# Two fused transformer blocks on one core: order of ScalarE and VectorE steps, and the end's residual sums on TensorE

## The chip, the core and the metric

The kernel runs as one program on one core of a Trainium2 chip. The core has five engines that run side by side, each with its own instruction queue worked off in order: TensorE (PE in the profile; PEld is its weight load), VectorE (DVE), ScalarE (ACT), GpSimd (POOL) and SyncE (SP), which here issues all DMAs. They meet only in semaphores. The metric is the device time of one execution, in microseconds; lower is better.

## The reference, cut to what matters

All is float32, with a sequence of 1024 tokens and a model width of 1024. The first block is an RMS norm, a projection, windowed attention over 128-token blocks, a bidirectional gated delta rule with four heads, an output projection and a squared-ReLU feed-forward part. The second is a hybrid layer of three mixers with gates. The places that the change touches compute this:

```
# gated delta rule, per direction and chunk (first block)
qk = einsum("bnhcd,bnhsd->bnhcs", q, k) * decay          # query products
decay = exp(where(causal, gc[..., :, None] - gc[..., None, :], -inf))
t_mat = triangular_solve(eye + a_mat, eye)
...
o = _rmsnorm(o_fwd + o_bwd, norm_w) * silu(z)
h = h + concatenate([attn, gdn], -1) @ w_out
h = h + square(relu(hn @ w_ffn_in)) @ w_ffn_out
...
# end of the second block
out = einsum('bsd,de->bse', merged, w_out)
return x + rms_norm(out, g_post)
```

## The kernel before, in words

Tensors lie feature-major: 128 features on the partitions, 1024 tokens in two halves of 512. A float32 product of the bulk kind is made as three products of split operands: `whi`/`wlo` (ScalarE copy, GpSimd subtraction) split a weight tile, and pairs such as `x1h`/`x1l` or `yah`/`yal` and `zh`/`zlo` split activations; lines 617, 619 and 621 are its three matmuls.

The stages are P1 (input projection, up to about 300 us), P2 (chunked delta rule and attention, about 300 to 580 us), P3 (output projection, about 580 to 672 us), the feed-forward part up to about 1270 us, the second block's projection, its mixers, and P5 (branch and output products, from about 2100 us).

The order of the work is not written out by hand. Every step is added to a `Plan` with an engine, a rank and, where wanted, a list `behind` of steps of the same engine that must come first. `rehearse` runs each step against a cost model, `settle` simulates all five queues (lines 242 to 314) and takes on each engine the step that can start first, lower rank first among equals. What comes out is one fixed list of steps per engine, which is then emitted. A change of a rank or of a `behind` so changes the order of the lists from its place on. On the chip, each engine works its list off strictly in order, and waits at each step for the semaphores of what the step needs.

Steps that matter here. In P2, direction d and chunk step i have: `gcl`, `bel`, `kkl` (row and matrix loads, SyncE), `dd` (VectorE), `ebx` (d, i), two kinds of exponentials on ScalarE (lines 1102 to 1109), `sc` and `tex` (scalings at 2069 to 2072, spread at 2047, GpSimd), `qk` (query products, TensorE, line 687) and its copy out of the bank, `qkc` (line 1094), then three levels of triangular inversion `la`, `lb`, `lx` (lines 739, 732, 719) with `lp`, `lt` (VectorE) and `ltt` (ScalarE). `qk`, `la`, `lb` and `lx` share a ring of three PSUM banks, so a later one waits for the copy of an earlier one. `qkc` for i > 0 writes where stage P1 had its data and therefore waits for the DMAs `z_out` (2) and (3) that save it. The chain over chunks is `cR`, `cT` (line 687), `cn` (ScalarE), `co` (784, 785), `cO` (1524), `ckd`, `cs`. The last four steps of a direction also norm the output: `gsq` (1134), `gs` (794), `gr` (964, 966), `gn` (1540).

At the end of P2, `zm` (h, j) (VectorE, 1591) multiplies the normed output of half h by the gate, `zh` and `zlo` split it, `yah` (1159) and `yal` (1362) split the attention output. P3 starts with half 1 and needs all of them. `ws` (i, c) (VectorE, lines 1717 to 1730) are four sums of weight halves of feed-forward pair i; they need only the pair's weights, loaded at 562 us. `evd` (b) empties the bank of bulk job b; jobs 46 to 61 are P3's.

At the end of the kernel, `osum` (1) (lines 943 and 946) sums the squares over the partitions into bank 7, `or` (1) takes the reciprocal root, and for each of the eight tiles m: `og` (VectorE, 2004) scales the tile in place, `ofd` (VectorE, 2008) for even m or `ofp` (GpSimd, 2136) for odd m adds the residual `M.xr`, and `o1` (SyncE) writes 256 KB to the output. All DMA issues carry the line of one helper, L2146, and most ScalarE copies that of another, L960.

Of the kernel before, what the change touches and what calls it, by code (L numbers as in the profile page):

```python
# [18 lines left out]
TOP = len(LEVELS) - 1  # L19
# [15 lines left out]
PIECES = [(qb, 0, 128 * qb + 128) for qb in range(4)] + [(qb, *k) for qb in range(4, 8) for k in ((512, 128 * qb + 128), (0, 512))]  # L35
WHOLE, TWOS = 34, 15
LAST = 31 + WHOLE
FIRST_UNIT = 224 + 7 * TWOS + 7 * TWOS % 2
TWO_TURNS = (0, 1, 2, 3, 5, 4, 6)
TWO_BANKS = (2, 3, 4, 5, 6, 7)  # L40
# [139 lines left out]
class Plan:  # L180
# [26 lines left out]
    def done(self, name, *key):  # L207
        if self.value is None:
            return name, key
        return self.sems[self.group(name, key)], self.value[name, key]  # L210
# [389 lines left out]
def tensor_engine(e, q, K):  # L600
    M, B, p = K.mem, K.bulk, K.plan
    C, banks, done, part, tick = M.C, M.banks, p.done, p.part, p.tick
# [338 lines left out]
    def osum(h):  # L941
        q.wait_ge(done("oac", h, 6 if h else 7), done("or", 0) if h else done("qd", TWOS - 1, 6))
        last = e.matmul(banks[7][:, :], ones, M.acc5[h][:, :], start=True, stop=h == 0)
        if h:
            q.wait_ge(done("osq", 1, 7))
            last = e.matmul(banks[7][:, :], ones, M.sqr5[15 % 3][:, :], start=False, stop=True)
        last.then_inc(*tick("osum", h))

    return dict(mp=mp, mm=mm, nsum=nsum, bt=bt, ksum=ksum, ktr=ktr, vtr=vtr, vatr=vatr, gtr=gtr, gcum=gcum, gt2=gt2, kkb=kkb, qk=qk,
                la=la, lb=lb, lx=lx, cR=cR, cT=cT, co=co, ckd=ckd, gs=gs, aqk=aqk, atr=atr, apv=apv, fsum=fsum, fa=fa, fb=fb, n1=n1, n2=n2, vt=vt, pm=pm,  # L950
                sl=sl, st=st, sv=sv, gp=gp, osum=osum)


def scalar_engine(e, q, K):
# [364 lines left out]
    def orr(h):  # L1319
# [2 lines left out]
        q.wait_ge(part("or", (h,), 1))  # L1322
        e.activation(banks[7][:, :] if h else M.rb5[0][:, :], M.rb5[h][:, :], ACT.Exp, scale=-0.5).then_inc(*tick("or", h))

    return {"whi": whi, "sq1": sq1, "nr": nr, "x1h": x1h, "ev": ev, "btc": btc, "cw": cw, "silu": silu, "sqk": sqk, "kr": kr, "ktc": ktc, "vtc": vtc,
            "vatc": vatc, "vsilu": vsilu, "gb": gb, "ge": ge, "gf": gf, "kkc": kkc, "lex": lex, "qkc": qkc, "ebx": ebx, "ltt": ltt, "cn": cn, "gsq": gsq, "gq": gq, "zs": zs, "gr": gr, "ae": ae,
            "atc": atc, "yah": yah, "zh": zh, "hsq": hsq, "hsq2": hsq2, "fr": fr, "x2h": x2h, "th": th, "fe": fe, "fsq": fsq, "xh": xh, "f1": f1, "vh": vh, "na": na, "nc": nc, "x3h": x3h, "mask": mask,
            "vc": vc, "qh": qh, "qe": qe, "se": se, "sx": sx, "stc": stc, "bs": bs, "bh": bh, "gsig": gsig, "mh": mh, "osq": osq, "or": orr}


def vector_engine(e, q, K):
# [809 lines left out]
def sync_engine(e, q, K):  # L2141
# [288 lines left out]
        start(K.out[:, :, 0:512], M.xr[:, :, :], "o0")  # L2430

    def o1(m):
        q.wait_ge(done("ofp" if m % 2 else "ofd", 1, m))
        start(K.out[:, m, 512:1024], M.xr[:, m, :], "o1", m)

    return dict(wp=wp, wpre=wpre, wpair=wpair, wb=wb, xl=xl, hst=hst, ho=ho, hx2=hx2, c0=c0, c1=c1, x=x, rows=rows, hb=hb, oh=oh, wload=wload, b3=b3, gT_out=gT_out, qa_out=qa_out, z_out=z_out, kk_out=kk_out, kk_in=kk_in, gS=gS, inv_out=inv_out, inv_in=inv_in, gcl=gcl, bel=bel, kkl=kkl, qk_out=qk_out, qk_in=qk_in, abias=abias,
# [7 lines left out]
class Kernel:  # L2444
# [320 lines left out]
SIGNALS = {  # L2765
    "bulk_pe": "mp mm", "first_pe": "nsum ksum ktr vtr vatr gtr gcum gt2 bt kkb",
    "prep_pe": "qk la lb lx", "chain_pe": "cR cT co ckd", "gnorm_pe": "gs", "attn_pe": "aqk atr apv", "ffnorm_pe": "fsum n1 n2", "hidden_pe": "fa", "out_pe": "fb",
    "two_pe": "gp", "stick_pe": "sl st sv vt pm", "outnorm_pe": "osum",
    "weights_act": "whi", "first_act": "sq1 nr x1h zs btc cw silu sqk kr ktc vtc vatc vsilu gb ge gf kkc lex", "evac_act": "ev",
    "prep_act": "qkc ebx ltt", "chain_act": "cn", "gnorm_act": "gsq gr", "attn_act": "ae atc",  # L2770
# [55 lines left out]
def first_layer(p, K):  # L2826

    B = K.bulk
# [66 lines left out]
    for i in range(8):  # L2895
        for d in range(2):
            r = 4 + i / 8
            add("sp", "inv_in", d, i, rank=r)
            add("pool", "tex", d, i, rank=r - 1)
            add("sp", "gcl", d, i, rank=r)  # L2900
            add("sp", "bel", d, i, rank=r)
            add("dve", "dd", d, i, rank=r)
            add("act", "ebx", d, i, rank=r)
            add("pool", "sc", d, i, rank=r)
            add("dve", "a1", d, i, rank=r)
            before = [("lx", (d, i - 2, TOP))] if i >= 2 else [("lb", (0, 0, TOP)), ("lb", (1, 0, TOP))] if i else []
            add("sp", "kkl", d, i, rank=r)
            add("dve", "a2", d, i, rank=r)
            if i < 4:
                add("pe", "qk", d, i, rank=r, ring="prep", frees=[("qkc", (d, i))], behind=before)  # L2910
                add("act", "qkc", d, i, rank=r)
                add("sp", "qk_out", d, i, rank=r)
            else:
                add("sp", "qk_in", d, i, rank=r)
            add("dve", "qkm", d, i, rank=r)
            for l in range(len(LEVELS)):
                add("pe", "la", d, i, l, rank=r, ring="prep", frees=[("lp", (d, i, l))])
                add("dve", "lp", d, i, l, rank=r)
                add("pe", "lb", d, i, l, rank=r, ring="prep", frees=[("lt", (d, i, l))])
                add("dve", "lt", d, i, l, rank=r)  # L2920
                add("pe", "lx", d, i, l, rank=r, ring="prep", frees=[("ltt", (d, i, l))])
                add("act", "ltt", d, i, l, rank=r)
            if i:
                add("pe", "cR", d, i, rank=2, ring="chain", frees=[("cr", (d, i))], behind=[("co", (d, i - 1))])
                add("dve", "cr", d, i, rank=2)
            add("pe", "cT", d, i, rank=2, ring="chain", frees=[("cn", (d, i))])
            add("act", "cn", d, i, rank=2)
            add("pe", "co", d, i, rank=2, ring="chain", frees=[("cO", (d, i))], behind=[("co", (1 - d, 7 - i))] if i >= 4 else ())
            add("dve", "cO", d, i, rank=2)
            if i < 7:  # L2930
                if i:
                    add("pool", "csc", d, i, rank=2)
                add("pe", "ckd", d, i, rank=2, ring="chain", frees=[("cs", (d, i))], behind=[("co", (d, i))])
                add("dve", "cs", d, i, rank=2)
            if i >= 4:
                add("act", "gsq", d, i, rank=3)
                add("pe", "gs", d, i, rank=3, ring="chain", frees=[("gr", (d, i))])
                add("act", "gr", d, i, rank=3)
                add("dve", "gn", d, i, rank=3)
# [25 lines left out]
    for h in range(2):  # L2965
        for j in range(4):
            add("sp", "zl", h, j, rank=4 - h)
            add("sp", "ya", h, j, rank=4 - h)
            add("dve", "zm", h, j, rank=4 - h)
            add("act", "zh", h, j, rank=4 - h)  # L2970
            add("pool", "zlo", h, j, rank=4 - h)
            add("act", "yah", h, j, rank=4 - h)
            add("dve", "yal", h, j, rank=4 - h)
        for g in range(4):
            add("sp", "hx", g, h, rank=6 - h)
# [25 lines left out]
    for i in range(16):  # L3001
        for x in range(2):
            add("sp", "wpair", i, x, rank=2)
        for c in (3, 2, 1, 4):
            add("dve", "ws", i, c, rank=0.7 if i < 2 else 1.7)
        add("act", "fe", i, rank=1)
        add("dve", "fu2", i, rank=1)
        add("dve", "fu3", i, rank=1)
        add("dve", "fu4", i, rank=1)
        for t, name in ((0, "fc11"), (6, "fc22"), (2, "fc21"), (3, "fc12")):  # L3010
            add("dve", name, i, rank=0.5 if i < 2 and t == 2 else 1)
            add("act", "fsq", i, t, rank=0.6 if i < 2 else 1.5)
        add("dve", "ft3", i, rank=0.6 if i < 2 else 2.5)
        add("dve", "ft2", i, rank=0.6 if i < 2 else 2.5)
        add("pool", "ft1", i, rank=0.6 if i < 2 else 2.5)
        add("pool", "ft4", i, rank=0.6 if i < 2 else 2.5)
        was = []
        for t in STORED:
            add("sp", "hst", i, t, rank=3, behind=was)
            was = [("hst", (i, t))]  # L3020
# [39 lines left out]
def second_layer(p, K):  # L3060
# [65 lines left out]
    for h in range(2):  # L3126
        add("sp", "xr", h)
        for m in range(8):
            for br in (1, 2):
                add("dve", "macc", h, m, br, rank=2)  # L3130
            add("act", "mh", h, m, rank=2)
            add("pool", "ml", h, m, rank=2)
            add("act", "osq", h, m, rank=0.5 if h and m == 7 else 3)
            if h == 0 or m < 7:
                add("dve", "oac", h, m, rank=3)
        add("pe", "osum", h, rank=1)
        add("act", "or", h, rank=1)
        for m in range(8):
            add("dve", "og", h, m, rank=8 if h == 0 else 1, behind=[] if h else [("macc", (1, 7, 2))])
            add("pool" if h and m % 2 else "dve", "ofp" if h and m % 2 else "ofd", h, m, rank=8 if h == 0 else 1)  # L3140
            if h:
                add("sp", "o1", m, rank=1)
    add("sp", "o0")
# [189 lines left out]
```

## Time and profile before

| | us |
|---|---|
| median of 2 timed runs | 2361.67 |
| the two runs | 2360.87 and 2362.47 |
| the profiled execution, own time | 2359.35 |
| its span, first to last instruction | 2357.5 |
| TensorE busy | 2277.7 |
| VectorE busy | 1591.2 |
| ScalarE busy | 1105.6 |
| GpSimd busy | 1097.8 |
| mean granted TensorE clock | 0.992 |

The profile is one execution. Its start times are microseconds from the span's start. A timeline row gives start, duration, engine, line, operation, the names of what it writes and reads, their shapes, how many such instructions were merged, and in brackets how long the engine idled before it and what ended that.

### The profile page before, as it was taken

How to read it: one execution, taken by the hardware profiler on the slowest of the kernel's cores; microseconds unless marked ns; L12 is line 12 of the kernel's file. 1: busy time of each engine (PE TensorE's matmuls, PEld its weight loads, DVE VectorE, ACT ScalarE, POOL GpSimd, SP SyncE). 2: the span in 40 equal slices, each digit the busy share in tenths (PEclk: the TensorE clock that was granted, in tenths of full speed). 3: DMA queues.
4: the chain of work that ended last, by engine and by line, in shares of the span. 5: the costliest groups of instructions: out<-in, count | busy, mean ns of one | idle time of the engine just before them, and what ended most of it. 6: DMA issues, size and time to landing. Idle time of an engine off the chain costs nothing.

```text
span 2357.5 us, 32339 instructions
## 1 busy us (share of the span) xinstructions
PE 2277.7 (97%) x11939; PEld 1800.3 (76%) x11939; DVE 1591.2 (67%) x2156; ACT 1105.6 (47%) x1960; POOL 1097.8 (47%) x690
## 2 busy tenths in 40 slices
PE   8999978998989999999999999999999999999997
PEld 6778866666877888888887777677678788888885
DVE  7864367676578655498648868878978665545746
ACT  5653245565255555544545546555523332225652
POOL 2212266663345766656777311111114675556764
PEclk9999999999999999999999999999999999999999
DMA  4113343325214544675552411111023432238554
GB/s 160 45 45 96 111 142 85 87 68 190 102 54 166 186 158 158 212 228 175 162 157 88 139 37 45 37 45 50 32 85 114 154 121 107 107 129 295 191 170 143
DMA packets 148265, 287.44 MB, mean 122 GB/s; under 512 B 27107, under 2 KB 39651, under 8 KB 148108
## 3 DMA queue, kind: packets, MB, share of 16 engines
q1 hardware_dynamic: 148108, 285.38, 36.4%
q8 instruction: 95, 1.56, 0.3%
q14 instruction: 62, 0.51, 0.1%
HBM read 206.86 MB, written 78.46 MB: 121 GB/s over the span
## 4 chain that ended last, share of the span: by engine, by line
PE 79%; DVE 9%; issue 4%; DMA 3%; POOL 2%; ACT 2%; SPq 1%; POOLq 0%; DVEq 0%; ACTq 0%
PE bank L617 12%; PE bank L621 12%; PE bank L619 12%; PE bank L840 10%; PE bank L838 10%; PE bank L836 10%; PE bank L927 2%; PE bank L687 2%; PE bank L901 2%; PE bank L914 2%; DVE t L1362 1%; ACT t L960 1%; POOL t L2021 1%; DMA g_scr<-t 1%; DVE t L1353 1%
## 5 line engine op out<-in xcount | busy, mean ns | idle before, releaser
L2021 POOL TENSOR_TENSOR t<-t,t 128x512 fp32r<-128x512 f32 (+1 forms) x494 | 817.2, 1665 | 1075.1 <-ACT t L960 1059.5
L960 ACT ACTIVATE t<-t 128x512 fp32r<-128x512 f32 (+1 forms) x688 | 449.5, 677 | 672.5 <-PE bank L840 250.7
L617 PE MATMUL bank<-t,t 128*128 128x512 f32 x1360 | 551.0, 405 | 7.9 <-ACT t L960 7.7
L621 PE MATMUL bank<-t,t 128*128 128x512 f32 x1360 | 532.2, 391 | 1.8 <-DVE t L1362 1.3
L619 PE MATMUL bank<-t,t 128*128 128x512 f32 x1360 | 531.5, 391 | 0.0
L836 PE MATMUL bank<-t,t 128*128 128x512 f32 x1316 | 514.0, 391 | 9.9 <-DVE t L1741 8.3
L838 PE MATMUL bank<-t,t 128*128 128x512 f32 x1316 | 513.3, 390 | 1.6 <-POOL t L2021 1.6
L840 PE MATMUL bank<-t,t 128*128 128x512 f32 x1316 | 513.2, 390 | 1.5 <-DVE t L1362 1.5
L617 PEld LDWEIGHTS bank<-t,t 128*128 128x128 f32 x1360 | 256.3, 188 | 73.3 <-issue 21.9
L621 PEld LDWEIGHTS bank<-t,t 128*128 128x128 f32 x1360 | 255.9, 188 | 58.9 <-DVE t L1362 2.2
L619 PEld LDWEIGHTS bank<-t,t 128*128 128x128 f32 x1360 | 256.5, 189 | 54.6 <-issue 4.8
L836 PEld LDWEIGHTS bank<-t,t 128*128 128x128 f32 x1316 | 247.5, 188 | 62.9 <-DVE t L1741 8.7
L838 PEld LDWEIGHTS bank<-t,t 128*128 128x128 f32 x1316 | 247.5, 188 | 55.3 <-POOL t L2021 3.7
L840 PEld LDWEIGHTS bank<-t,t 128*128 128x128 f32 x1316 | 247.5, 188 | 54.5 <-DVE t L1362 3.6
L960 ACT ACTIVATE t<-bank 128x512 f32<-128x512 f32 (+3 forms) x267 | 150.1, 579 | 212.6 <-PE bank L914 49.7
L1362 DVE TENSOR_TENSOR t<-t,t 128x512 fp32r<-128x512 f32 x192 | 181.9, 962 | 76.0 <-ACT t L960 75.4
L1971 DVE TENSOR_TENSOR t<-t,bank 128x512 f32<-128x512 f32 x105 | 70.3, 682 | 104.7 <-PE bank L840 103.9
L1897 DVE TENSOR_TENSOR_SCAN t<-t,t 128x512 f32<-128x512 f32 (+3 forms) x96 | 104.8, 1092 | 3.3
L1353 DVE TENSOR_TENSOR t<-t,t 128x512 f32<-128x512 f32 x55 | 74.9, 1362 | 28.1 <-ACT t L1317 15.2
L1380 DVE SCALAR_TENSOR_TENSOR t<-t,t,t 128x1024 f32<-128x1024 f32 x48 | 76.3, 1594 | 14.5 <-ACT t L960 13.2
L1657 DVE TENSOR_TENSOR t<-t,bank 128x512 f32<-128x512 f32 x48 | 32.9, 686 | 61.5 <-PE bank L621 55.2
L687 PEld LDWEIGHTS bank<-t,t 128*128 128x128 f32 x416 | 53.8, 202 | 10.7 <-ACT t L960 5.3
(244 smaller groups left out, 2738.3 us busy)
## 6 DMA issues: line engine op xcount, KB each, us to landing
t<-in_w SPq DMA_DIRECT2D x87, 512.0 KB, 3.4
hid_scr<-t SPq DMA_DIRECT2D x112, 256.0 KB, 2.3
t<-hid_scr SPq DMA_DIRECT2D x112, 256.0 KB, 2.8
t<-in_wf SPq DMA_DIRECT2D x80, 256.0 KB, 3.4
t<-in_wf SPq DMA_DIRECT2D x36, 512.0 KB, 3.9
g_scr<-t SPq DMA_DIRECT2D x36, 512.0 KB, 3.0
t<-g_scr SPq DMA_DIRECT2D x72, 256.0 KB, 3.5
t<-in_wo SPq DMA_DIRECT2D x24, 512.0 KB, 3.4
```

What stands on the lines that cost most here:

```text
L617: e.matmul(ps[:, :], hi[:, w, :], XH[:, x, hs], start=k == 0, stop=False)
L619: e.matmul(ps[:, :], lo[:, w, :], XH[:, x, hs], start=False, stop=False)
L621: last = e.matmul(ps[:, :], hi[:, w, :], XL[:, x, hs], start=False, stop=k == j.nk - 1)
L687: last = e.matmul(ps[:, 128 * j:128 * j + 128], a(j), b(j), start=True, stop=True)
L836: e.matmul(ps, hi, XH, start=start, stop=False)
L838: e.matmul(ps, lo, XH, start=False, stop=False)
L840: return e.matmul(ps, hi, XL, start=False, stop=stop)
L960: return e.activation(out, in_, ACT.Copy, **kw)
L1353: tt(acc[:, :], acc[:, :], sq[:, :], ALU.add).then_inc(*tick(*name))
L1362: return tt(out, x, high.bitcast(F32), ALU.subtract)
L1897: e.tensor_tensor_scan(x[:, ::-1], one_c.broadcast_to([128, nk]), m_[:, ::-1], 0.0, ALU.mult, ALU.add).then_inc(*tick("ss", a, i, p_))
L2021: return e.tensor_tensor(out, x, high.bitcast(F32), ALU.subtract)
```

## The change

It has four parts. ScalarE's `ebx` (1,1) must come behind `qkc` (0,1) and (0,2) in its queue. `yah` (1, j) must come behind `ltt` (1,7,TOP). The weight sums `ws` (0, c) must come behind `evd` (54). At the end, for m in (0, 2, 4, 6) the residual sum is made on TensorE: `oxr` multiplies the identity with the residual tile into bank 1 + m//2, `oad` adds the identity times the scaled tile, and ScalarE's `oxe` copies the bank into `M.xr`, from where the output DMA takes it. Tiles 1, 3 and 5 stay with GpSimd, and tile 7 goes from GpSimd to VectorE, with a rank behind the scalings.

```diff
+SUMMED = (0, 2, 4, 6)
...
+    def oxr(m):
+
+        q.wait_ge(done("xr", 1), done("ev", B.at["o", 1 + m // 2, 1]))
+        e.matmul(banks[1 + m // 2][:, :], ident, M.xr[:, m, :], start=True, stop=False).then_inc(*tick("oxr", m))
+
+    def oad(m):
+        q.wait_ge(done("og", 1, m))
+        e.matmul(banks[1 + m // 2][:, :], ident, M.OF[:, m, :], start=False, stop=True).then_inc(*tick("oad", m))
...
+    def oxe(m):
+        q.wait_ge(done("oad", m))
+        copy(M.xr[:, m, :], banks[1 + m // 2][:, :]).then_inc(*tick("oxe", m))
...
     def o1(m):
-        q.wait_ge(done("ofp" if m % 2 else "ofd", 1, m))
+        q.wait_ge(done("oxe", m) if m in SUMMED else done("ofp" if m < 7 else "ofd", 1, m))
         start(K.out[:, m, 512:1024], M.xr[:, m, :], "o1", m)
...
-            add("act", "ebx", d, i, rank=r)
+            add("act", "ebx", d, i, rank=r, behind=[("qkc", (0, 1)), ("qkc", (0, 2))] if (d, i) == (1, 1) else ())
...
-            add("act", "yah", h, j, rank=4 - h)
+            add("act", "yah", h, j, rank=4 - h, behind=[("ltt", (1, 7, TOP))] if h else ())
...
-            add("dve", "ws", i, c, rank=0.7 if i < 2 else 1.7)
+            add("dve", "ws", i, c, rank=0.7 if i < 2 else 1.7, behind=[] if i else [("evd", (54,))])
...
             add("dve", "og", h, m, rank=8 if h == 0 else 1, behind=[] if h else [("macc", (1, 7, 2))])
-            add("pool" if h and m % 2 else "dve", "ofp" if h and m % 2 else "ofd", h, m, rank=8 if h == 0 else 1)
+            if h and m in SUMMED:
+                add("pe", "oxr", m, rank=2, behind=[("osum", (1,))])
+                add("pe", "oad", m, rank=1)
+                add("act", "oxe", m, rank=1)
+            else:
+                add("pool" if h and m < 7 else "dve", "ofp" if h and m < 7 else "ofd", h, m, rank=8 if h == 0 else 2)
```

## Rows read from the trace of the kernel before

**Rows 1.** The page, part 1: busy us, share of the span, instructions, by engine.

```profile
PE 2277.7 (97%) x11939; PEld 1800.3 (76%) x11939; DVE 1591.2 (67%) x2156; ACT 1105.6 (47%) x1960; POOL 1097.8 (47%) x690
```

**Rows 2.** Timeline of TensorE, 324 to 332 us.

```profile
324.22 1.09 PE L719 MATMUL bank<-t,t 128*128 128x128 f32 x4 [5.84 <-ACT t L960]
325.10 6.04 PE L687 MATMUL bank<-t,t 128*128 128x128 f32 x32
331.07 0.68 PE L732 MATMUL bank<-t,t 64*64 64x64 f32 x16
```

**Rows 3.** Timeline of TensorE, 574 to 582 us.

```profile
579.67 2.07 PE L794 MATMUL bank<-t,t 128*128 128x512 f32 x2 [4.94 <-ACT t L1134]
```

**Rows 4.** Timeline of ScalarE, 320 to 326 us.

```profile
320.69 0.63 ACT L1106 ACTIVATE t<-t 128x512 f32<-128x512 f32 x1 [2.54 <-DVE t L1423]
321.23 1.26 ACT L1108 ACTIVATE t<-t,t 128x128 f32<-128x128 f32 x4
322.99 1.08 ACT L960 ACTIVATE t<-bank 128x512 f32<-128x512 f32 x2 [0.50 <-DMA z_scr<-t]
325.35 1.14 ACT L960 ACTIVATE t<-bank,t 128x128 f32<-128x128 f32 x4 [1.27 <-PE bank L719]
```

**Rows 5.** The tensor z_scr, 290 to 335 us: its two DMA issues and their landing.

```profile
L2146 SPq DMA_DIRECT2D z_scr<-t x2: 332/441/550, 298.6 to 314.8; - x2
...
DMA to landing us min/median/max: 2.6/5.4/8.1
```

**Rows 6.** Timeline of GpSimd, 319 to 327 us.

```profile
325.31 1.26 POOL L2047 TENSOR_TENSOR t<-t,t 128x512 f32<-128x512 f32 x1 [0.63 <-DVE t L1478]
```

**Rows 7.** Windows: stretch: length, busy by engine, granted clock, DMA share, GB/s.

```profile
326.00:328.00 2.00, 2.00 (x11) 2.00 (x11) 1.43 (x2) 1.44 (x4) 2.00 (x3) 0.50 1.02 342
```

**Rows 8.** Timeline of VectorE, 567 to 588 us.

```profile
567.53 0.68 DVE L1717 TENSOR_TENSOR t<-t,t 128x512 f32<-128x512 f32 x1
568.25 2.73 DVE L1722 TENSOR_TENSOR t<-t 128x512 f32<-128x512 f32 x1
...
575.11 3.24 DVE L1591 TENSOR_TENSOR t<-t,t 128x512 f32<-128x512 f32 x2
578.28 0.68 DVE L1524 TENSOR_TENSOR t<-t,bank 128x512 f32<-128x512 f32 x1
...
585.54 0.68 DVE L1362 TENSOR_TENSOR t<-t,t 128x512 fp32r<-128x512 f32 x1
```

**Rows 9.** Timeline of GpSimd, 567 to 588 us.

```profile
567.78 5.41 POOL L2021 TENSOR_TENSOR t<-t,t 128x1024 fp32r<-128x1024 f32 x2 [12.19 <-ACT t L960]
574.77 2.44 POOL L2021 TENSOR_TENSOR t<-t,t 128x1024 fp32r<-128x1024 f32 x1 [1.57 <-ACT t L960]
```

**Rows 10.** Timeline of ScalarE, 567 to 588 us.

```profile
571.33 0.63 ACT L966 ACTIVATE t<-t 128x512 f32<-128x512 f32 x1
```

**Rows 11.** Timeline of VectorE, 633 to 640 us.

```profile
638.54 0.69 DVE L1606 TENSOR_TENSOR t<-t,bank 128x512 f32<-128x512 f32 x1 [3.37 <-PE bank L621]
```

**Rows 12.** Timeline of all engines, 2335 to 2360 us; SPq is SyncE issuing DMAs.

```profile
2340.99 1.02 PE L943 MATMUL bank<-t,t 128*128 128x512 f32 x2
...
2341.68 0.59 ACT L960 ACTIVATE t<-bank 128x512 f32<-128x512 f32 x1
...
2341.85 1.12 PE L946 MATMUL bank<-t,t 128*128 128x512 f32 x2
...
2344.94 1.41 DVE L2004 SCALAR_TENSOR_TENSOR t<-t,t,bank 128x512 f32<-128x512 f32 x2 [7.20 <-ACT bank L1323]
...
2346.98 7.20 SPq L2146 DMA_DIRECT2D out_y<-t  x8
```

**Rows 13.** The output tensor, 2346.5 to 2358 us: its eight DMAs' time to landing.

```profile
DMA to landing us min/median/max: 2.0/2.0/2.0
```

**Rows 14.** The DMA view, 2345 to 2358 us: GB/s in 40 equal slices.

```profile
GB/s 0 0 0 0 0 0 0 0 113 372 322 0 328 372 246 391 277 6 359 384 252 372 240 44 378 359 252 384 196 63 391 347 6 0 0 0 0 0 0 0
```

**Rows 15.** Windows (columns as in rows 7), 2344 to 2346 us.

```profile
2344.00:2346.00 2.00, 0.00 (x0) 0.00 (x0) 1.06 (x2) 0.88 (x2) 0.00 (x0) 1.00 0.00 0
```

More of the change, by code:

```diff
@@ L947, in osum @@
         last.then_inc(*tick("osum", h))
+    def oxr(m):
[4 more added lines that the diff above has]
+        e.matmul(banks[1 + m // 2][:, :], ident, M.OF[:, m, :], start=False, stop=True).then_inc(*tick("oad", m))
     return dict(mp=mp, mm=mm, nsum=nsum, bt=bt, ksum=ksum, ktr=ktr, vtr=vtr, vatr=vatr, gtr=gtr, gcum=gcum, gt2=gt2, kkb=kkb, qk=qk,
                 la=la, lb=lb, lx=lx, cR=cR, cT=cT, co=co, ckd=ckd, gs=gs, aqk=aqk, atr=atr, apv=apv, fsum=fsum, fa=fa, fb=fb, n1=n1, n2=n2, vt=vt, pm=pm,
-                sl=sl, st=st, sv=sv, gp=gp, osum=osum)
+                sl=sl, st=st, sv=sv, gp=gp, osum=osum, oxr=oxr, oad=oad)
 def scalar_engine(e, q, K):
@@ L1327, in scalar_engine @@
             "atc": atc, "yah": yah, "zh": zh, "hsq": hsq, "hsq2": hsq2, "fr": fr, "x2h": x2h, "th": th, "fe": fe, "fsq": fsq, "xh": xh, "f1": f1, "vh": vh, "na": na, "nc": nc, "x3h": x3h, "mask": mask,
-            "vc": vc, "qh": qh, "qe": qe, "se": se, "sx": sx, "stc": stc, "bs": bs, "bh": bh, "gsig": gsig, "mh": mh, "osq": osq, "or": orr}
+            "vc": vc, "qh": qh, "qe": qe, "se": se, "sx": sx, "stc": stc, "bs": bs, "bh": bh, "gsig": gsig, "mh": mh, "osq": osq, "or": orr, "oxe": oxe}
 def vector_engine(e, q, K):
@@ L2767 @@
     "prep_pe": "qk la lb lx", "chain_pe": "cR cT co ckd", "gnorm_pe": "gs", "attn_pe": "aqk atr apv", "ffnorm_pe": "fsum n1 n2", "hidden_pe": "fa", "out_pe": "fb",
-    "two_pe": "gp", "stick_pe": "sl st sv vt pm", "outnorm_pe": "osum",
+    "two_pe": "gp", "stick_pe": "sl st sv vt pm", "outnorm_pe": "osum oxr oad",
     "weights_act": "whi", "first_act": "sq1 nr x1h zs btc cw silu sqk kr ktc vtc vatc vsilu gb ge gf kkc lex", "evac_act": "ev",
```

2 rows, old and new, of the table SIGNALS are left out of this document.

## The prediction

> **What bounds the kernel now.** I read the page's first part, then TensorE's timeline where it stands still, then the other engines around the places that the diff touches. TensorE is busy 97% of the span [rows 1]: nothing can be won where it runs back to back, only where it stands still. Two of its waits lie at the edited places: one of 5.84 us ahead of 324.22 us, at line 719, on a ScalarE copy [rows 2]; and one of 4.94 us ahead of 579.67 us, at line 794, on ScalarE's square [rows 3]. The third place is the tail, where TensorE has nothing left and the time is that from the last bank to the last output DMA. A wait moved within the long stages costs nothing; one moved at these places goes to the end of the kernel, since the bulk products follow each other in a fixed order.
>
> **Part 1, the copies ahead of the exponentials (`ebx` (1,1) behind `qkc` (0,1), (0,2)).** Nothing is added; ScalarE's order changes. It now runs `ebx` (1,1) from 320.69 to 322.49 us and then idles 0.50 us, and that wait is ended by the z_scr transfer, not by the exponentials [rows 4]. The transfer is `z_out` of head 3: SyncE issues it at 314.8 us, and the slower of the stretch's two landings takes 8.1 us, so it lands at 322.9 [rows 5]. `qkc` waits for it in either order, so the copies still run from 322.99 to 324.07 us, TensorE's transposes (line 719) still start just behind, and the exponentials, 1.8 us long, now begin at 324.0 and end at 325.8. Queued behind them is the scaled copy `ltt` (1,0,2), today at 325.35 [rows 4]: 0.5 us later. Its reader `cT` (1,0) stands at the end of 6.04 us of line 687 products that TensorE has queued [rows 2], and GpSimd's `sc` (1,1) needs the first exponential only at 326.6, behind the engine's spread [rows 6]: both are hidden. SyncE's queue is unchanged up to here, `z_out` stands where it stood. So I take 0. The planner is the unknown: it plans from `ebx` (1,1)'s new place on and may reorder later steps of this latency-bound stage. Bounds: below, the wait vanishes and the next limit is GpSimd's spread (line 2047), which ends at 326.57 [rows 6] while its reader (line 732) starts at 331.07 [rows 2], −4.5 us; above, a reordered step opens one more hole like the present one, 5.8 us plus the half clock behind it. That clock is granted 0.50 between 326 and 328 us [rows 7], the lower level (1.2 GHz), after the engine stood still; some 6 us of work at it costs another 3 us: +9.
>
> **Part 2, the first weight sums put off to `evd` (54), and `yah` (1, j) behind `ltt` (1,7,2).** The four sums `ws` (0, c) stand on VectorE from 567.53 to 574.35 us (lines 1717 to 1730); `gn` (0,7), the `zm` products, the last `cO`, `yal` follow without a pause up to 586.22 [rows 8], and TensorE's first bulk product of the next stage waits for exactly these. Alone a sum takes 0.68 us; the middle two take 2.73 [rows 8], each until GpSimd's 128x1024 subtraction beside it ends (5.41 us for two [rows 9]). So most of the 6.8 us is waiting for GpSimd. Step by step after the change: the Exp of `gr` (0,7) ends at 571.96 [rows 10], some 0.2 earlier with `ltt` ahead of `yah`; `gn` (0,7) must wait until GpSimd's subtraction ends, near 572.7; then `gn`, `zm` (1,0), `zm` (1,1), at some 0.66 each, to 574.7; the last `co` product ends at 574.73 in today's trace, so `cO` runs at 574.7 instead of 578.28: 3.5 us earlier [rows 8]. Now GpSimd's next subtraction, 574.77 to 577.21 [rows 9], which today stands in front of `zm` (1,0), stands in front of `yal` (1,0). It comes at its old time (0.25 us earlier at most, as its weight tile's DMA follows the subtraction before it), and behind it are today 11.45 us up to the end of `yal` (1,3); of these `zm` (1,0), `zm` (1,1) and `cO`, 2.0 us, have moved ahead, while about 0.4 us more of GpSimd's 1.3 us operations comes to stand between VectorE's: 9.85 us. The gain is 2.0 − 0.4 = 1.6; I take −1.5 us, since `zm` (1,1) ends just as GpSimd starts and may lose that race. The hole of 4.94 us itself shrinks by more, but TensorE then only waits for the same operands.
>
> The Trainium skill (SBUF — State Buffer, "SBUF: two separate sides") says that VectorE with two SBUF inputs and GpSimd exclude each other for a whole instruction. The trace agrees, by 2.73 beside 0.68 us [rows 8]. By that rule the put-off sums save less than they occupy, as above; without it the whole chain would move with `cO`, −3.5 us. Both are weighed as cases below.
>
> Where the sums go (near 634 us) VectorE idles up to 3.37 us between evacuations [rows 11], so 4 x 0.68 us is hidden, and their first readers are the weight splits some 40 us later; without that cover it would be +2.8. `yah` (1,0) moves from 569.1 to about 572.3 us on ScalarE; `yal` (1,0) waits for the last `co` anyway: 0. Bounds of the part: −3.5 and +0.5 us.
>
> **Part 3, the tail.** Today VectorE scales eight tiles from 2344.94 us on, two in 1.41 us, so 0.66 us apart and the first done at 2345.69; its own four adds stand between, and GpSimd's last add comes out last. SyncE has issued the eighth output DMA at 2353.85 (2346.98 + 7.20, less the 0.33 of one issue) [rows 12], its landing takes 2.0 us [rows 13] and the span ends 1.65 us behind it. After: eight scalings without adds end at 2350.3. TensorE's four residual products and four end products: the two of `osum` start at 2340.99 and 2341.85, so one takes 0.86 us [rows 12]. The four residual ones fit from 2342.7 to 2346.15, ahead of need by little; the first end product ends at 2347.2, its copy (0.59 us [rows 12]) at 2347.8. The first DMA is thus issued at 2347.83, 0.85 us later than today. The last operands: tile 6 scaled at 2349.65, product to 2350.7, copy to 2351.4; GpSimd's third add between 2350.5 (1.26 us for an operation of this size, [rows 6]) and 2351.5; VectorE's add of tile 7 by 2351.1 to 2352. All eight are issued between 2347.8 and 2352, faster than 256 KB pass: at the 370 to 390 GB/s of full slices [rows 14] one takes 0.69 us. So the transfers queue: 2347.83 + 2.0 + 7 x 0.69 = 2354.66 against 2355.85 today: −1.2 us. Bounds: if transfers overlap, the last issue sets the end, 2351.5 + 2.0 = 2353.5, −2.3; if TensorE falls to the lower clock, products take 1.72 us and the eight end at 2356.5, +0.6 + 2.0 = 2359.1, +3.2. The clock is still 1.00 from 2344 to 2346 us, though TensorE's last product ended at 2343 [rows 12, 15], and now it works on.
>
> **Sum.** 0 − 1.5 − 1.2 = −2.7 us. Against the profiled execution's own 2359.35 us (span 2357.5, 1.85 around it) that is 2356.65. The two timed runs lie 2.3 us above it, median 2361.67; on their footing I predict 2359.0 us. Two per cent is 47 us, about what a measurement of this kernel can tell from no change; no case here comes near.
>
> **Rivals.** (a) *The hole closes.* The copies follow `ebx` (0,1) and TensorE's 5.8 us wait goes, up to GpSimd's spread: −4.5 more, 2354.5. For it: the hole is the longest of the stage, its releaser is inferred, and a wait for several events is put down to the last one only. Against: the releaser row names the transfer [rows 4, 5]. TensorE's clock would then not drop; the Trainium skill (TensorE: Matmul & The Clock Gate, "HAM oscillation — how this bites in real kernels") describes such drops behind waits, and here 0.50 behind the wait agrees [rows 7]. (b) *VectorE's chain moves as a whole*, 3.5 instead of 1.5 us: 2357.0. For it: VectorE is busy without a break until 586.22 [rows 8]. Against: GpSimd's operations do not move with it. (c) *Slower than before:* the new plan sets a transpose on TensorE behind a ScalarE copy that is queued behind an exponential whose row load is late (direction 1, steps 1 to 3, 325 to 400 us). Price +9 for a full hole with its half clock, so 2368.0; it decides from 2.7 us on, a third of such a hole. For it: three-bank ring, in-order queues, operations planned at other durations than they have. Against: with the planner's own durations the copies move by under 1 us there, so little should be reordered.
>
> **Chances.** Forecast 0.50, (a) 0.12, (b) 0.20, (c) 0.18, half of that with a partial hole. The range 2353.5 to 2363.5 takes in the forecast, (a), (b) and small forms of (c). Faster by over 2%: 0.01; within: 0.98; slower: 0.01.
>
> **What would show it.** ScalarE's copies at 323.0 us still behind the z_scr landing and the line 719 wait still near 5.8 us (wrong if under 3). `cO` (1,7) near 574.8, the end of `yal` (1,3) near 584.7 us. In the tail a first output DMA about 0.85 us later and eight transfers back to back, the last landing 1.2 us earlier. Further holes between 325 and 560 us would prove (c).

## The result: 0.3% slower, and the profile after

Twelve runs of the changed kernel have a median of 2369.62 us (2365.40 to 2372.14), eleven of the kernel before, on the same chip, 2360.87 us. The ratio is 1.0033, 95% interval [1.0024, 1.0042]: some 8 us slower. The forecast was 2359.0 us with a range up to 2363.5. The profiled execution has a span of 2364.8 us against 2357.5, and the page's first part hardly differs from [rows 1]:

```profile
PE 2291.7 (97%) x11955; PEld 1807.2 (76%) x11955; DVE 1583.8 (67%) x2153; ACT 1105.1 (47%) x1964; POOL 1091.2 (46%) x689
```

Lines of the changed kernel are 1 to 14 higher than before: L687 is L688, L621 is L622, ScalarE's copy L960 is L970. Other kernels are shifted in their own way. Part 1's own place first. TensorE, 323 to 333 us:

```profile
324.26 1.09 PE L720 MATMUL bank<-t,t 128*128 128x128 f32 x4 [5.88 <-ACT t L970]
325.14 4.85 PE L688 MATMUL bank<-t,t 128*128 128x128 f32 x32
329.92 0.68 PE L733 MATMUL bank<-t,t 64*64 64x64 f32 x16
```

ScalarE, 319 to 328 us:

```profile
323.03 1.08 ACT L970 ACTIVATE t<-bank 128x512 f32<-128x512 f32 x2 [4.70 <-DMA z_scr<-t]
324.00 0.63 ACT L1116 ACTIVATE t<-t 128x512 f32<-128x512 f32 x1
324.52 1.27 ACT L1118 ACTIVATE t<-t,t 128x128 f32<-128x128 f32 x4
325.69 1.13 ACT L970 ACTIVATE t<-bank,t 128x128 f32<-128x128 f32 x4
```

These answer to [rows 2, 4]. The copies start at 323.03 instead of 322.99 us, still released by the z_scr transfer; the exponentials have moved behind them; the hole at the transposes is 5.88 instead of 5.84 us. The line 688 products behind it are done 1.1 us earlier than before (329.99 against 331.14 us), and of that nothing is left one step on: `co` (1,1) ends at 375.2 us in both. So nothing was won or lost here, and this early part of the stage is not where the 8 us are.

They are further on. Windows of the kernel before, 450 to 580 us (columns as in [rows 7]):

```profile
450.00:500.00 50.00, 45.80 (x488) 33.13 (x487) 42.59 (x99) 30.45 (x88) 34.26 (x22) 1.00 0.31 88
500.00:550.00 50.00, 44.64 (x465) 33.88 (x464) 29.01 (x62) 28.90 (x77) 23.10 (x15) 1.00 0.50 168
550.00:580.00 30.00, 21.76 (x197) 16.63 (x196) 20.67 (x26) 17.21 (x35) 14.14 (x8) 0.99 0.24 81
```

The same of the changed kernel:

```profile
450.00:500.00 50.00, 40.78 (x416) 30.22 (x415) 38.72 (x82) 26.73 (x76) 31.43 (x20) 0.91 0.26 76
500.00:550.00 50.00, 49.36 (x490) 37.14 (x489) 29.72 (x63) 28.94 (x71) 21.78 (x15) 0.98 0.37 127
550.00:580.00 30.00, 25.55 (x228) 19.13 (x227) 17.27 (x42) 16.88 (x43) 9.86 (x5) 0.94 0.34 118
```

From 450 to 500 us TensorE does 416 products instead of 488, stands still for 9.2 instead of 4.2 us, and its clock is granted 0.91 instead of 1.00. The work it left out comes in the next two windows, where TensorE is now busy 49.36 of 50 us. The two longest waits of that window, in TensorE's timeline, and what the clock does around them, in windows of 4 us (1.00 is 2.4 GHz, 0.50 is 1.2 GHz, and a figure between is the mean of a window with both):

```profile
480.41 0.46 PE L785 MATMUL bank<-t,t 128*128 128x128 f32 x2 [2.27 <-ACT t L970]
...
495.65 1.11 PE L720 MATMUL bank<-t,t 128*128 128x128 f32 x4 [3.27 <-DVE t L1515]
```

```profile
480.00:484.00 4.00, 3.59 (x20) 3.62 (x21) 1.87 (x5) 4.00 (x15) 0.36 (x1) 0.63 0.01 4
484.00:488.00 4.00, 4.00 (x36) 3.77 (x36) 2.04 (x4) 2.85 (x8) 3.65 (x4) 0.94 0.22 72
...
492.00:496.00 4.00, 0.73 (x13) 0.59 (x10) 3.85 (x3) 0.59 (x2) 4.00 (x2) 0.84 0.44 131
496.00:500.00 4.00, 4.00 (x25) 1.94 (x24) 1.26 (x3) 1.14 (x4) 1.74 (x1) 0.50 0.00 0
```

Both waits have time at the lower level in or behind them (0.63; 0.84 and then 0.50). In the kernel before, all five windows from 480 to 500 us read 1.00, and attention products of blocks 4 to 6 stand between the steps of the chain there. Matching every step of the plan with its instructions in the trace shows which steps moved (end of each, us):

| | before | after | exponentials alone | after, attention early |
|---|---|---|---|---|
| `ao` (4), attention of block 4 | 488.7 | 510.3 | 510.4 | 491.7 |
| `ao` (5) | 526.6 | 542.1 | 542.2 | 524.1 |
| `ao` (7), the last | 565.3 | 585.4 | 586.8 | 565.9 |
| `co` (1,4), the chain | 483.5 | 483.6 | 484.4 | 486.6 |
| `co` (1,5) | 519.8 | 524.5 | 524.5 | 520.7 |
| `co` (1,6) | 550.4 | 552.8 | 552.9 | 550.9 |
| `co` (1,7), its last | 574.7 | 580.9 | 582.2 | 574.9 |
| `yal` (1,3), last operand of job 46 | 586.2 | 591.8 | 595.8 | 586.1 |
| products of job 46 | 589.5 | 596.9 | 600.2 | 589.6 |
| `osum` (1) | 2343.0 | 2352.0 | 2354.4 | 2344.5 |
| end of span behind `osum` (1) | 14.6 | 12.8 | 14.6 | 12.8 |

(The two columns on the right are experiments below.) Attention is 15 to 22 us late from block 4 on, and the chain 6.2 us at `co` (1,7). It does not lose these in one place: it is 4.7 us late at `co` (1,5), behind the waits above, makes that good down to 2.4 us at `co` (1,6), and loses the other 3.8 us in its last step. That step shows what stands in its way. ScalarE, 566 to 577 us, from the last of its exponentials for attention block 7 on (line 1157), and TensorE there:

```profile
568.61 0.20 ACT L1157 ACTIVATE t<-t 128x4 f32<-128x4 f32 x1
569.02 2.00 ACT L970 ACTIVATE t<-t 128x1024 fp32r<-128x1024 f32 x2 [0.21 <-PE bank L786]
570.93 0.61 ACT L1144 ACTIVATE t<-t 128x512 f32<-128x512 f32 x1
571.45 0.58 ACT L970 ACTIVATE t<-bank 128x512 f32<-128x512 f32 x1
```

```profile
571.60 1.13 PE L795 MATMUL bank<-t,t 128*128 128x512 f32 x2 [2.67 <-ACT t L1144]
572.65 0.68 PE L740 MATMUL bank<-t,t 64*64 64x64 f32 x8
```

The exponentials of block 7 (`ae`, twice 2.2 us) run from 564.1 to 568.8 us, two weight copies and a square follow, and only then comes the chain's copy `ltt` (1,7,1), at 571.45 us. TensorE's `lb` (1,7,2) (line 740) needs this copy, and it also stands behind the norm's product (line 795), which waits 2.67 us for the square. In the kernel before, the same exponentials were done at 550.3 us, `ltt` (1,7,1) came at 563.1 and `lb` (1,7,2) at 566.5 us. So attention that is late costs the chain on ScalarE, too, and not only by the products that TensorE lacks. No run moves these steps alone; it is read from the traces. From `co` (1,6) to `co` (1,7) the chain takes 28.1 us here and 29.4 (twice) and 33.9 us in the three kernels below with late attention, and 24.0 to 25.3 us in the nine profiles with attention in time.

At the end, `yah` (1,0) comes at 587.0 us instead of 569.1: in ScalarE's list it now stands behind `gr` (1,7), and it needs `ao` (7). TensorE, 583 to 593 us, answers to [rows 3]:

```profile
583.59 1.08 PE L824 MATMUL bank<-t,t 128*64 128x512 f32 x4 [1.82 <-ACT t L970]
584.60 1.13 PE L795 MATMUL bank<-t,t 128*128 128x512 f32 x2
587.77 0.47 PE L618 MATMUL bank<-t,t 128*128 128x512 f32 x1 [2.05 <-ACT t L970]
...
590.03 0.59 PE L622 MATMUL bank<-t,t 128*128 128x512 f32 x1 [1.55 <-DVE t L1376]
590.43 0.63 PE L618 MATMUL bank<-t,t 128*128 128x512 f32 x1
```

The 4.94 us hole ahead of the norm's products is gone, but `apv` (7,1) (L824), attention's last product, now ends at 584.67, and bulk job 46 begins at 587.77. Its product of 0.63 instead of 0.39 us shows the lower clock again. From job 46 to `osum` (1) the two kernels take 1755.1 and 1753.4 us. The tail, all engines from 2350 us, answers to [rows 12]:

```profile
2350.88 1.12 PE L947 MATMUL bank<-t,t 128*128 128x512 f32 x2
...
2353.97 5.36 DVE L2018 SCALAR_TENSOR_TENSOR t<-t,t,bank 128x512 f32<-128x512 f32 x8 [7.20 <-ACT bank L1333]
...
2355.45 3.91 POOL L2150 TENSOR_TENSOR t<-t,t 128x512 f32<-128x512 f32 x3 [14.17 <-DVE t L2018]
...
2356.32 0.60 ACT L970 ACTIVATE t<-bank 128x512 f32<-128x512 f32 x1 [2.39 <-PE bank L957]
...
2356.94 4.48 SPq L2160 DMA_DIRECT2D out_y<-t  x8
...
2359.88 0.60 ACT L970 ACTIVATE t<-bank 128x512 f32<-128x512 f32 x1 [0.72 <-PE bank L957]
```

The first output DMA is issued 4.95 us behind `osum` (1) (4.01 before), but all eight in 4.48 us instead of 7.20, and the span ends 12.8 instead of 14.6 us behind it.

### The profile page after: what moved, and what is told of

It reads as the page before. It is cut to its first block, busy times and chain, and to the rows that moved or that the text cites. A ratio compares the mean times of both kernels' runs of the same rounds, so it can differ in the third digit from the quotient of the medians.

```text
span 2364.8 us, 32375 instructions
## 1 busy us (share of the span) xinstructions
PE 2291.7 (97%) x11955; PEld 1807.2 (76%) x11955; DVE 1583.8 (67%) x2153; ACT 1105.1 (47%) x1964; POOL 1091.2 (46%) x689
## 4 chain that ended last, share of the span: by engine, by line
PE 85%; DVE 8%; issue 3%; ACT 2%; DMA 2%; SPq 1%; POOL 0%; DVEq 0%; ACTq 0%; POOLq 0%
PE bank L618 12%; PE bank L622 12%; PE bank L620 12%; PE bank L841 11%; PE bank L839 11%; PE bank L837 11%; PE bank L688 2%; PE bank L928 2%; PE bank L902 2%; PE bank L915 2%; PE bank L824 1%; ACT t L970 1%; DVE t L1376 1%; PE bank L720 1%; PE bank L814 1%
## 5 line engine op out<-in xcount | busy, mean ns | idle before, releaser
L970 ACT ACTIVATE t<-t 128x512 fp32r<-128x512 f32 (+1 forms) x688 | 447.9, 676 | 670.9 <-PE bank L841 254.2
L622 PE MATMUL bank<-t,t 128*128 128x512 f32 x1360 | 532.7, 392 | 2.1 <-DVE t L1376 1.6
L622 PEld LDWEIGHTS bank<-t,t 128*128 128x128 f32 x1360 | 256.2, 188 | 59.2 <-DVE t L1376 2.4
L970 ACT ACTIVATE t<-bank 128x512 f32<-128x512 f32 (+3 forms) x271 | 152.5, 579 | 229.7 <-PE bank L915 49.6
L688 PEld LDWEIGHTS bank<-t,t 128*128 128x128 f32 x416 | 53.2, 201 | 19.0 <-DVE t L1545 6.3
```

The costliest lines, as they stand in the source:

```text
L622: last = e.matmul(ps[:, :], hi[:, w, :], XL[:, x, hs], start=False, stop=k == j.nk - 1)
L688: last = e.matmul(ps[:, 128 * j:128 * j + 128], a(j), b(j), start=True, stop=True)
L970: return e.activation(out, in_, ACT.Copy, **kw)
```

## The experiments

Every kernel below was timed in five rounds beside the kernel before on the same chip; each ratio is to that. "By hand" means: the planner makes its lists as for the kernel named, and then single steps are moved in them with

```diff
+def move(ks, step, after):
+    ks.remove(step)
+    ks.insert(ks.index(after) + 1, step)
```

so that nothing else is reordered.

**The exponentials alone, by the planner** (`a_only`): the kernel before with the first part of the change and no other.

```diff
-            add("act", "ebx", d, i, rank=r)
+            add("act", "ebx", d, i, rank=r, behind=[("qkc", (0, 1)), ("qkc", (0, 2))] if (d, i) == (1, 1) else ())
```

> Only the first part: ebx (1,1) behind qkc (0,1) and (0,2), the rest as before, lists planned anew. Theory R (the new plan, not the swap, costs the time): most of the 8.8 us of loss and more, since the tail gives back some 1.8 us and the put-off sums up to 1.5: +9 to +13 us, with attention steps of blocks 5 to 7 some 16 to 20 us later than before and yah (1,j) behind ao (7). Rival Q (the sums put off or yah's new place cost it): about 0, -1 to +2 us.

Measured: 2370.77 us, ratio 1.0038 [1.0025, 1.0052]. The whole loss is in this one line, with the attention times of the table's third column.

**The exponentials alone, by hand** (`swap_only`):

```diff
+        move(order["act"], ('ebx', (1, 1)), ('qkc', (0, 2)))
```

> The lists of the kernel before, all five, with one step moved by hand: ebx (1,1) behind qkc (0,2) in ScalarE's list. Theory R: 0 us, -1 to +1, the line 719 wait still 5.8 us, ended by the z_scr landing. Rival P (the exponentials that come 3.3 us later hold up direction 1 themselves): a good part of the loss, +5 to +10 us.

Measured: 2361.57 us, ratio 1.0002 [0.9993, 1.0011]; `ao` (7) ends at 564.0, `co` (1,7) at 574.3, as before. The same move on ScalarE's queue without the replanning costs nothing. So it is not the exponentials' new place but the lists that the planner makes from it.

**The other three parts, by the planner** (`bcd`): the changed kernel without that line.

> The change without its first part: yah behind ltt (1,7,2), ws (0,c) behind evd (54), and the new tail. Theory R: faster than before by what I forecast for these parts, with the tail at 1.8 us as the changed kernel's profile shows it: -2.5 to -3.5 us. Rival Q: slower than before, +5 to +9 us.

Measured: 2360.04 us, ratio 0.9995 [0.9986, 1.0003]. `cO` (1,7) ends at 574.38 instead of 578.95, as forecast (574.8), but `yal` (1,3) only at 584.80. VectorE, 571 to 584 us, and GpSimd, there:

```profile
573.69 0.69 DVE L1538 TENSOR_TENSOR t<-t,bank 128x512 f32<-128x512 f32 x1
574.30 2.35 DVE L1376 TENSOR_TENSOR t<-t,t 128x512 fp32r<-128x512 f32 x1
576.57 3.45 DVE L1605 TENSOR_TENSOR t<-t,t 128x512 f32<-128x512 f32 x2
579.94 3.44 DVE L1376 TENSOR_TENSOR t<-t,t 128x512 fp32r<-128x512 f32 x2
...
584.12 0.68 DVE L1376 TENSOR_TENSOR t<-t,t 128x512 fp32r<-128x512 f32 x1
```

```profile
573.74 9.08 POOL L2035 TENSOR_TENSOR t<-t,t 128x1024 fp32r<-128x1024 f32 x5 [2.03 <-ACT t L970]
```

As long as GpSimd works back to back, to 582.8 us, VectorE's products of two SBUF operands take 1.7 to 2.35 us each, and alone 0.68. Taking the sums out lets VectorE start earlier into the same alternation. The Trainium skill (SBUF — State Buffer, "SBUF: two separate sides") says that a VectorE instruction with two SBUF inputs and a GpSimd one that reads SBUF lock each other out for a whole instruction; the trace agrees, by 1.7 to 2.35 beside 0.68 us.

**The tail alone** (`d_only`): the kernel before with the diff's `oxr`, `oad`, `oxe` and `o1` only.

> Only the new tail: residual sums of tiles 0, 2, 4, 6 on TensorE. The end behind the last osum product shrinks from 14.6 to 12.8 us, so -1.8 us (-1.2 to -2.4), nothing else moves. If the profile of one execution misleads, 0.

Measured: 2360.21 us, ratio 0.9996 [0.9987, 1.0004]; behind `osum` (1) 12.8 instead of 14.6 us. The profile's 1.8 us lies within the interval of the timed ratio, and so does zero.

**All four parts by hand** (`all_by_hand`): the tail as in the diff, and

```diff
+        move(order["act"], ('ebx', (1, 1)), ('qkc', (0, 2)))
+        move(order["act"], ('yah', (1, 0)), ('ltt', (1, 7, 2)))
+        move(order["dve"], ('ws', (0, 4)), ('evd', (54,)))
...
+        move(order["dve"], ('ws', (0, 3)), ('evd', (54,)))
```

> All four parts, but set by hand into the lists of the kernel before, so nothing else is reordered: ebx (1,1) behind qkc (0,2), yah (1,0) behind ltt (1,7,2), ws (0,c) behind evd (54), the tail from the changed kernel. Theory R: the loss is gone, -1.5 to -2.5 us against before (tail -1.8, the rest about 0). Rival P (one of the moved steps costs it itself): +5 to +9 us.

Measured: 2358.80 us, ratio 0.9992 [0.9983, 1.0001], and in a second set (`all_by_hand_again`, below) 2359.18. What the change does to the instructions named in it, without replanning, comes out at −2 us, on the edge of what five rounds can tell.

**The changed kernel with its exponentials put back** (`after_undo_swap`): its lists, in which only this step returns to its old place.

```diff
+        move(order["act"], ('ebx', (1, 1)), ('ebx', (0, 1)))
```

> The changed kernel's lists with one step put back by hand: ebx (1,1) right behind ebx (0,1), as before. Theory R: still slow, +7 to +10 us, as the changed kernel. Rival P: the loss goes, about -2 us.

Measured: 2369.81 us, ratio 1.0037 [1.0024, 1.0049]; `ao` (7) 587.3. The new lists cost as much with the old order of the two steps. With `swap_only` this separates the lists from the place of the one step, from both sides.

**The changed kernel with attention early** (`full_attn30`): one rank, that of the attention steps of blocks 0 to 5.

```diff
-        r = 3.9 + n / 8 if n < 6 else 2 + n / 8
+        r = 3.0 + n / 8 if n < 6 else 2 + n / 8
```

> The changed kernel with attention ranks of blocks 0 to 5 at 3.0 + n/8 in place of 3.9 + n/8, so that the planner takes attention earlier. It plans the last attention output (ao 7) at 573 us, as in the plan of the kernel before (572), not at 583. Theory L (the loss is the late attention: products of blocks 4 to 7 pushed to the end of the stage, where yah waits for ao 7): the loss goes, -3 to +1 us. Rival S (any new order of the delta chain costs, whatever the place of attention): +4 us or more.

Measured: 2359.13 us, ratio 0.9994 [0.9986, 1.0003], so the 8 us are back with all four parts in. Its lists are far from those of the kernel before, too (TensorE's order differs in some 70 places, the changed kernel's in some 60, though its stretches are longer), so being reordered is not by itself what costs. Windows, 450 to 580 us:

```profile
450.00:500.00 50.00, 44.99 (x493) 32.14 (x492) 39.04 (x103) 28.81 (x80) 28.27 (x18) 0.97 0.28 81
500.00:550.00 50.00, 48.12 (x504) 36.58 (x503) 28.27 (x67) 31.29 (x84) 24.77 (x15) 1.00 0.53 180
550.00:580.00 30.00, 24.15 (x208) 18.09 (x206) 15.99 (x24) 19.90 (x41) 14.43 (x8) 1.00 0.24 79
```

493 products in the first stretch, like the 488 before and unlike the 416: attention fills the chain's waits again. The exponentials of block 7 are done at 550.8 us, and the chain's last step, from `co` (1,6) to `co` (1,7), takes 24.0 us, against 24.3 before and 28.1 in the changed kernel.

**The kernel before with attention late** (`before_late_attn`): the reverse, and nothing of the change.

```diff
-        r = 3.9 + n / 8 if n < 6 else 2 + n / 8
+        r = 4.0 + n / 8 if n < 6 else 2 + n / 8
```

> The kernel before, with one number changed: the rank of the attention steps of blocks 0 to 5 is 4.0 + n/8 instead of 3.9 + n/8. No other edit, so ebx (1, 1) stands where it stood and none of the four parts is in. The planner answers with lists in which the attention of block 7 ends late, ao (7) planned for 586.0 us, as in the changed kernel (plan 583 there, 572.5 in the kernel before). Theory L (what costs is attention that is left for the end of the stage, where yah, and so the first bulk product of the next stage, waits for it; the exponentials' place is only one way to get such lists): ao (7) ends at 585 us or later in the profile, the first bulk job some 5 to 8 us later than in the kernel before, and the time is 5 to 10 us longer: about 2368, ratio 1.002 to 1.004. Rival S (the cost comes with the exponentials' place, not with late attention): the time is that of the kernel before within 1.5 us.

Measured: 2363.69 us, ratio 1.0009 [1.0000, 1.0017], between the two expectations. `ao` (7) ends at 585.1 as wanted, and job 46 at 592.9, 3.3 us later than before. Here attention was traded for an earlier chain: `co` (1,4) ends at 468.7 us, 15 us ahead of the kernel before, and in 450 to 500 us TensorE is busy 44.61 us, though it does only 432 products. But late attention takes the lead away again: 9.6 us are left of it at `co` (1,6), nothing at `co` (1,7) (574.7 us). The last step takes 33.9 us, and as in the changed kernel the exponentials of block 7, 560.9 to 567.1 us, stand in front of a copy of the chain (`ltt` (1,7,2), 567.5 us, when its input was ready at 563.8). So late attention costs the time of `yah` and job 46 in both kernels, and the chain's last step in both. What differs is the lead: this kernel had one to lose. The changed kernel had none at `co` (1,4) and was late at `co` (1,5) and (1,6), behind a stretch in which attention was held back, TensorE stood still and its clock fell.

**GpSimd's weight subtraction later** (`bcd_wlo_late`): `bcd`, with

```diff
+        move(order["pool"], ('wlo', (25,)), ('zlo', (1, 3)))
+        move(order["sp"], ('wload', (27,)), ('zl', (0, 3)))
```

> The change without its first part, and GpSimd's subtraction of weight tile 25 set by hand behind zlo (1,3), with SyncE's load of tile 27 behind zl (0,3). Theory G (the put-off sums save nothing because GpSimd and VectorE take turns, and GpSimd's 2.4 us subtraction now stands in front of yal (1,0)): the end of yal (1,3) 2 us earlier than in bcd, time -2 us against it, so -3 us against before. If the transition is bound by something else: 0 against bcd.

Measured: 2361.62 us, ratio 1.0003 [0.9994, 1.0012], a miss. Moved behind `zlo` (1,3), the subtraction (583.32 to 586.10) ran just ahead of `yal` (1,3), which ended at 586.80, 2.0 us later than in `bcd`. VectorE there:

```profile
582.15 1.76 DVE L1562 SCALAR_TENSOR_TENSOR t<-t,t,t 128x512 f32<-128x512 f32 x1
583.83 2.30 DVE L1617 TENSOR_TENSOR t<-t 128x8 f32<-128x8 f32 x1
586.05 0.15 DVE L1618 TENSOR_TENSOR t<-t 128x8 f32<-128x8 f32 x1
```

Even a VectorE operation on 128x8 took 2.30 us beside it, where the next of that size took 0.15. So the run moved the wait instead of removing it, and doesn't test what `yal` would gain with no subtraction near it.

**Filler products, and the same kernel without them** (`hand_filled`, `all_by_hand_again`), on one chip. `all_by_hand`, with six products into a bank that nobody reads ahead of each of the second, third and fourth group of job 46:

```diff
+            if b == FILLED and k in (1, 2, 3) and not isinstance(e, Rehearsal):
+                q.wait_ge(done("ltt", 1, 7, TOP))
+                for _ in range(FILLERS):
+                    e.matmul(banks[5][:, :], hi[:, w, :], XH[:, x - 1, hs], start=True, stop=True)
```

> all_by_hand with 6 filler products (128x512, into bank 5, which nobody reads) ahead of each of the second, third and fourth group of bulk job 46, where TensorE otherwise waits for yal (1, 1) to (1, 3). Nothing is left out of the computation. Question: all four parts set by hand shortened the chain up to yal (1, 3) by 1 to 2 us, but the kernel got no shorter; there the granted clock stood at 0.50 from 584 to about 591 us, and mm46 ended 5.4 us behind yal (1, 3), against 3.3 in the kernel before. Theory H (half clock ate the gain): with the fillers the clock is 1.00 or near it when yal (1, 3) comes, mm46 ends some 3.3 us or less behind yal (1, 3), 2 us earlier than in all_by_hand, and the time is 2 us below it: about 2357, ratio to the kernel before 0.998 to 0.999. Rival G (the chain itself is what it was, the difference is scatter of a profile): yal (1, 3) and mm46 stand where they stood, the time is that of all_by_hand, 2358.8 +- 1. A filler that is still running when the operand comes costs up to 0.4 us.

> The kernel all_by_hand once more, beside hand_filled on the same chip, so that the two can be compared: 2358.8 expected, granted clock 0.50 in 584 to 590 us again and mm46 5.4 us behind yal (1, 3) if the half clock belongs to this order of steps (theory H); mm46 some 3.3 us behind yal (1, 3) if it was chance of one execution (rival G).

Measured: 2359.32 us, ratio 0.9992 [0.9984, 1.0001], with the fillers; 2359.18 us, 0.9991 [0.9983, 1.0000], without. Windows without, then with them:

```profile
582.00:584.00 2.00, 0.97 (x3) 0.49 (x3) 2.00 (x4) 0.91 (x3) 0.00 (x0) 0.80 0.57 196
584.00:586.00 2.00, 1.78 (x4) 1.50 (x5) 2.00 (x3) 1.90 (x4) 1.70 (x2) 0.50 0.87 284
586.00:588.00 2.00, 2.00 (x6) 1.54 (x5) 2.00 (x2) 0.36 (x1) 1.60 (x1) 0.50 0.73 221
```

```profile
582.00:584.00 2.00, 1.55 (x7) 1.29 (x8) 2.00 (x2) 0.63 (x1) 1.54 (x1) 1.00 0.85 303
584.00:586.00 2.00, 2.00 (x11) 1.65 (x10) 2.00 (x5) 1.12 (x4) 0.00 (x0) 1.00 0.60 198
586.00:588.00 2.00, 2.00 (x10) 1.68 (x9) 2.00 (x2) 1.70 (x4) 1.90 (x2) 1.00 0.90 288
```

On the clock, the theory of the half clock holds: both profiles without fillers show 0.50 from 584 to 590 us, the one with them shows 1.00. Job 46 then ends 3.8 us behind `yal` (1,3) instead of 6.0 (again) and 5.4 (first), and 13.7 us behind `co` (1,7) instead of 15.0 and 15.1 (14.8 before, but 13.8 and 13.9 in `swap_only` and `d_only`, which have the old order here, too). On the time it fails: the expected 2 us are not in the medians. The rest of this profile, from job 46 to `osum` (1), took 0.9 us more, a stretch that varies by 3 us between all these profiles (1753.4 to 1756.6). What became of the 1.3 us can't be read from one execution each.

## Why the prediction was wrong

**The step that failed** is in part 1: "So I take 0. The planner is the unknown", with rival (c)'s argument against itself, "with the planner's own durations the copies move by under 1 us there, so little should be reordered". The cost of the new plan stood in the sum as 0; it measured some 10 us. The small move was enough: the lists first differ at 328 us on VectorE and at 341 us on TensorE, and from there TensorE's in some 60 places and VectorE's in some 90. The plan itself could have told, as it has `ao` (7) end at 583 us instead of 572. The constraint alone, with its new plan, costs 9.9 us (`a_only`), and without the new plan the same move is worth 0 (`swap_only`). A planner that takes whichever step can start first can turn on differences of any size. I had judged the size of the push, when what counts is what the new lists look like; that a close choice tips them is my reading of the planner and was not tested choice by choice.

**Rival (c)** was right in kind, with a chance of 0.18, too low. That its price of 9 us is nearly the measured one is luck, as the 9 us are made of other things than one full hole. The reordering does begin where it said, at step 1, but the price is not paid between 325 and 400 us (TensorE is busy 47.40 us from 350 to 400, against 46.27 before). Part of it is paid at steps 4 and 5, 450 to 500 us, in several waits, and the rest from 565 us on, in the chain's last step and ahead of job 46. Its mechanism was another, too: not a transpose behind a late exponential of the chain, but attention that no longer stands between the chain's steps, and whose exponentials and products then stand in front of the chain's last copies and of `yah`. The words under "What would show it" (further holes between 325 and 560 us) point at the first part only.

**Part 1, the copies.** Right in each term apart from the planner's: released by z_scr, the hole 5.88 us, `ltt` 0.34 us later and hidden. Rival (a) fell with that.

**Part 2, −1.5.** `cO` (1,7) came where forecast, 574.4 in `bcd`. From the end of `gr` (0,7) to `yal` (1,3) the chain takes 14.26 us before, 13.80 in `bcd`, 12.36 and 12.15 in the two profiles with all parts by hand. But `swap_only` and `d_only`, which don't have this part, take 13.74 and 13.67. So `bcd` shows no gain beyond what profiles differ by, and the kernel by hand 1.3 to 2.1 us, around the forecast. Rival (b), −3.5, fell: VectorE waits for GpSimd. What the sum lacked was TensorE's side. By hand it gets its first operands earlier, starts job 46 earlier, waits inside it, and works at the lower clock when the last operand comes: job 46 ends 5.4 and 6.0 us behind `yal` (1,3) instead of 3.3, which gives the gain back: from `gr` (0,7) to the end of job 46 it takes 17.7 and 18.1 us, against 17.0 to 17.6 in the three kernels without this part. So the term came out at about 0 and not at −1.5.

**Part 3, −1.2.** −1.8 in every profile with it (12.8 us behind `osum` (1) against 14.6). The mis-sized term is the queueing of transfers: the landings took 2.0 to 3.0 us each and overlapped, so the last issue, at 2360.8 us, 8.8 us behind `osum` (1) instead of 10.9, set the end, as in the lower bound. The first issue, 0.94 us later, was forecast 0.85. TensorE's clock held (a pair of its end products took 1.12 us, as the pair of `osum` did).

**The sum without replanning.** −2.7 was forecast; all four parts by hand measured 2358.8 and 2359.2, ratios 0.9992 and 0.9991. That agrees with the forecast within what can be measured, though by its parts it is 0, 0 and −1.8. The answer missed because the change as made is the named edits and a new plan. Of its +9.0 us at `osum` (1), 6.2 stand at `co` (1,7) (2.4 of them already at `co` (1,6)), 1.2 more at the end of job 46 (attention ahead of `yah`, half clock), 1.6 in the bulk stages, where no cause is shown and kernels scatter as much; −1.8 come back in the tail. The forecast also set 47 us as about what a measurement of this kernel can tell from no change; the interval of the measured ratio is some 2 us to either side. Not settled: which single choice in the planner's simulation tips the rest, what each of the late attention's places (TensorE's waits, ScalarE's copies, `yah`) costs by itself, and whether the tail's gain is real, as it is smaller than its interval.

## What to carry to other kernels

Where a planner writes the order, a constraint on one step is a request for a new schedule: before costing the edit, plan both and compare the lists, and to learn what the edit itself is worth, move the one step by hand in the old list. When work without deadlines is to fill a chain's waits, look at where it ends in the new plan, and at what of it stands in front of the chain's last steps on every engine: bringing attention forward by one rank brought the 8 us back with all four edits in. A count of products per stretch is a hint only: 416 instead of 488 in 50 us went with the loss, but 432 of them did not hold up the chain in `before_late_attn`. And an operand that comes earlier can start a job earlier, with waits inside it and a lower clock: here that gave back the 1.3 to 2.1 us it had won.

## What the runs showed of the hardware

TensorE's granted clock fell after waits far shorter than the 5.8 us one [rows 2]. In `all_by_hand_again` TensorE stood still for 1.42, 0.73 and 0.89 us between 579 and 584 us, with three products between two waits, and was then granted 0.50 until about 590 us, although it worked without a pause from 584.2 on; with 18 filler products in these waits it kept 1.00. And what VectorE waits for GpSimd does not shrink with its own operands: a product of 128x8 took 2.30 us beside a GpSimd subtraction (583.32 to 586.10 us), and 0.15 us right behind it (`bcd_wlo_late`).
